# One stage in place of three: experts, overflow branch and combination of a mixture-of-experts kernel

## The chip, the cores and the metric

The kernel runs on one core of a Trainium2 chip. The metric is the device time of one execution in microseconds (us); the kernel before took 1305.73 us in the median of three runs (1301.58 to 1308.01). PE is TensorE (PEld its weight loads), DVE is VectorE, ACT is ScalarE, POOL is GpSimd and SP is SyncE. A name with a q behind it (ACTq, POOLq) is the instruction queue of that engine: branches, semaphores, and DMAs that it issues.

## The reference, cut to what matters

One encoder block for 1024 tokens of width 1024: an attention and convolution mixer, and behind it a mixture of 32 experts. Each token picks one of 4 groups and in it the two best of 8 experts. All is float32. The end of it is what the change is about:

```python
def hierarchical_moe(h, w_rg, b_rg, w_re, b_re, w_gate, w_up, w_down):
    ...                                    # top-1 group, top-2 experts, weights of the two
    def expert_block(args):
        xb, e = args
        return (jax.nn.silu(xb @ w_gate[e]) * (xb @ w_up[e])) @ w_down[e]
    ybuf = lax.map(expert_block, ...)
    y = ybuf[dest] * sw[:, None].astype(h.dtype)
    return jax.ops.segment_sum(y, stok, num_segments=n_tok)
...
        h = h + ffn.reshape(bsz, L, D_MODEL)
    out = rmsnorm(h, final_norm)
    return out[:, N_META:]
```

## The kernel before, in words

The kernel is a row of stages. Each is an `nc.Block()`: every engine runs its own list of instructions in it, and at its end all five engines drain and meet before any of them goes into the next stage (a trace shows these as DRAIN and EVENT_SEMAPHORE at the line of the `with`). Within a stage the engines meet only at semaphores that the code names. The first stages (constants, mixers, output projection with router) end near 660 us; they also scatter each token's normalized row by its `slot_of` into `xrows` in DRAM, one block of 96 rows per expert. Three stages follow.

**`experts(..., "m", NE // 2, ...)`** (L1172, stage at L1280) goes through the 32 experts, two in a pass, in a loop of 15 passes (L1250) with a prologue and a closing step. Per expert SP loads six units of weights of 1 MB (L1309), ACT copies each into a rounded high part `wh` (L1350), DVE subtracts to get the low part `wl` (L1476), and PE multiplies in three passes per product (`three_passes`, L129 to L131). At the end of an expert ACT copies the result from PSUM to `ys` (`y_out`, L1360) and issues its store into `yrows` in DRAM (L1362), which counts up `stored[0]` or `stored[1]`. Behind the loop each engine loads `over_pairs` into a register (L1253): the number of pairs of extra blocks for experts with more than 96 rows. In the closing step ACT waits for all stores at its end, and then the stage's meeting follows.

**`experts(..., "x", None, ...)`** is the same function for these extra blocks. Each engine's code stands in `eng.If(n > 0)` (the branch is at L1257); with these inputs n is 0, and no instruction of the body is in the trace: the engines jump over it and meet at the same line L1280 once more.

**`combine`** (L1583, stage at L1595) has buffers of its own. POOL gathers for each of 8 tiles of 128 tokens the two experts' rows from `yrows` into `y[t][0]` and `y[t][1]`: 16 indirect DMAs of 512 KB (L1600). SP loads `final_norm` to all partitions (L1607, 512 KB). Per tile, DVE adds the two weighted rows to the residual stream `c.mx` (L1641, two instructions), ACT squares and sums and makes the reciprocal root (L1623 to L1627), DVE scales by it and by the gain (L1633), and SP stores the tile (L1610). The order on DVE is written out: sum of tile t, then `finish(t - 1)`. Its first instruction waits for the gain. Four result buffers rotate. At its start ACT loads the table for logarithm and exponential (L1616).

Of the kernel before, what the change touches and what calls it, by code (L numbers as in the profile page):

```python
# [13 lines left out]
F32 = mybir.dt.float32  # L14
F32R = mybir.dt.float32r
BF16 = mybir.dt.bfloat16
I32 = mybir.dt.int32
# [1154 lines left out]
def experts(c, nc, tag, pairs, block0, w_gate, w_up, w_down):  # L1172
# [5 lines left out]
    with ExitStack() as ctx:  # L1178
# [17 lines left out]
        f = lambda name, shape, dt=F32: c.sb(ctx, tag + "_" + name, shape, dt)  # L1196
        over, onee, pairs_f, fits = f("over", [P, NE, NB_LESS]), f("onee", [P, NE]), f("pairs_f", [P, 1]), f("fits", [P, OVB // 2 + 1])
        if dynamic:
            NB = OVB + 1
            row_i, row_f = f("row_i", [P, BLK], I32), f("row_f", [P, BLK])  # L1200
            block_i, block_f = f("block_i", [P, NB], I32), f("block_f", [P, NB])
            lane_i, lane = f("lane_i", [P, 1], I32), f("lane", [P, 1])
            pick = f("pick", [P, NT, NE])
            ovs, full, isov, blk, row, slot, old = (f(n, [P, 2, NT]) for n in ("ovs", "full", "isov", "blk", "row", "slot", "old"))
            passes = f("passes", [P, 2 * NT, NB_LESS])
            in_row = f("in_row", [P, 2 * NT, BLK], BF16)
            in_block = f("in_block", [P, 2 * NT, NB])
            token_lane, token_tile = f("token_lane", [P, 2 * NT, NB], BF16), f("token_tile", [P, 2 * NT, NB], BF16)
            tokens = f("tokens", [BLK, NB])
            row_tokens = f("row_tokens", [BLK, NB], I32)  # L1210
            ovcmp = f("ovcmp", [P, OVB, NE])
            ove_f = f("ove_f", [P, OVB])
            over_expert = f("over_expert", [1, 1 + OVB], I32)
            p_lane, p_tile = px[:, 0:BANK], px[:, BANK:2 * BANK]
        S = {n: c.sem(f"{tag}_{n}") for n in ("w_hi", "w_lo", "unit_used", "x_turned", "x_hi", "x_lo",
                                              "silu_done", "h_done", "h_turned", "h_hi", "h_lo",
                                              "y_copied", "ids_ready", "counted", "made", "placed", "collected", "listed", "own", "passed")}
        raw_in = [c.sem(f"{tag}_raw_in{j}") for j in range(UNITS)] if dynamic else c.raw_in
        gathered = [c.sem(f"{tag}_gathered{s}") for s in range(2)]
        stored = [c.sem(f"{tag}_stored{s}") for s in range(2)]  # L1220


        def tiles4(ap):
            return ap.rearrange("p (b n) -> p b n", n=4 * BLK)

        def banks4(ap):
            return ap.rearrange("p (b n) -> p b n", n=BANK)[:, :, 0:4 * BLK]
# [5 lines left out]
        FIRST, INNER, CLOSING = (2, 0, -4)  # L1233
        GATE, UP, DOWN = (0, 1), (2, 3), (4, 5)

        def kinds(shift):
            return {FIRST: GATE + UP, INNER: GATE + UP + DOWN, CLOSING: DOWN}[shift]

        def rounds(eng, step, lists=lambda eng: None):

            def prologue():
                step(0, 0, 0, FIRST)
                step(0, 1, 1, INNER)

            def inner(i):
                for u in range(2):
                    step(i, u, i * 2 + u, INNER)
            if not dynamic:
                prologue()
                with eng.Fori(1, pairs) as i:  # L1250
                    inner(i)
                eng.wait_ge(S["counted"], 2)
                c.more[eng] = eng.value_load(c.over_pairs[0:1, 0:1], min_val=0, max_val=OVB // 2)  # L1253
                step(pairs, 0, pairs * 2, CLOSING)
                return
            n = c.more[eng]
            with eng.If(n > 0):  # L1257
                lists(eng)
                prologue()
                with eng.If(n > 1):  # L1260
                    with eng.Fori(1, n) as i:
                        inner(i)
                with eng.Else():
                    eng.nop()
                step(n, 0, n * 2, CLOSING)
            with eng.Else():
                eng.nop()

        def split(N, j):

            return N * UNITS + (UNITS + j + 1)

        def used(N, kind, shift=INNER):

            return N * UNITS + (RING + kind + shift + 1)

        def shift_of(N):
            return FIRST if isinstance(N, int) and N == 0 else INNER

        with nc.Block() as block:  # L1280
            @block.sync
            def _(sp):
                def load_x(k, slot):
                    sp.dma_start(xg[slot][:], c.xrows[bass.ds(k * BLK, BLK), :]).then_inc(gathered[slot], 16)

                def lists(sp):
                    sp.wait_ge(S["listed"], 1)

                def step(i, u, N, shift):
                    if dynamic:  # L1290
                        e, behind = (None if drop else sp.value_load(over_expert[0:1, bass.ds(at, 1)], min_val=0, max_val=NE - 1)
                                     for at, drop in ((N + 1, shift == CLOSING), (N, shift == FIRST)))
                    else:
                        e, behind = N, N - 1
                        if shift == FIRST:

                            for s in range(2):
                                sp.wait_ge(c.scattered[s], 16 * NT)
                            load_x(0, 0)
                            load_x(1, 1)  # L1300
                    for kind in kinds(shift):
                        j = kind + shift
                        if not dynamic and (shift == FIRST or (isinstance(N, int) and N == 1 and j < 2)):
                            continue
                        if not (shift == FIRST or (isinstance(N, int) and N == 1 and j < 2)):

                            sp.wait_ge(S["w_lo"], split(N, j - UNITS))
                        to, src = unit(raw[j], kind, behind if kind in DOWN else e, w_gate, w_up, w_down)
                        sp.dma_start(to, src).then_inc(raw_in[j], 16)  # L1309
                rounds(sp, step, lists)  # L1310

            @block.gpsimd
            def _(pool):
                def gather(slot, column, n):
                    nc.gpsimd.tensor_copy(ids[slot][:], row_tokens[:, column]).then_inc(S["ids_ready"], 1)
                    wait_apart(pool, S["ids_ready"], n, S["passed"])
                    nc.gpsimd.indirect_dma_start(out=xg[slot][:], out_offset=None, in_=c.z2rows[:, :],
                                                 in_offset=bass.IndirectOffsetOnAxis(ap=ids[slot][:, 0:1], axis=0)
                                                 ).then_inc(gathered[slot], 16)

                def lists(pool):
                    nc.gpsimd.iota(row_i[:], pattern=[[1, BLK]], base=0, channel_multiplier=0)
                    nc.gpsimd.iota(block_i[:], pattern=[[1, NB]], base=0, channel_multiplier=0)
                    nc.gpsimd.iota(lane_i[:], pattern=[[0, 1]], base=0, channel_multiplier=1).then_inc(S["made"], 1)
                    pool.wait_ge(S["listed"], 1)

                def step(i, u, N, shift):
                    if not dynamic:
                        if shift == CLOSING:
                            for s in range(2):  # L1330
                                pool.wait_ge(gathered[s], i * 16 + 16)
                        return
                    if shift == FIRST:
                        gather(0, slice(0, 1), 1)
                    if shift == CLOSING:
                        pool.wait_ge(gathered[0], i * 16 + 16)
                        return

                    pool.wait_ge(S["x_turned"], N + 1)
                    gather(1 - u, bass.ds(N + 1, 1), N + 2)  # L1340
                rounds(pool, step, lists)

            @block.scalar
            def _(act):
                def high(N, u, j):
                    s = (UNITS * u + j) % RING
# [17 lines left out]
                def step(i, u, N, shift):  # L1364
                    if shift != CLOSING:
                        for kind in GATE:
                            high(N, u, kind + shift)
# [348 lines left out]
```

## Time and profile before

| what | us |
|---|---|
| median of three runs (1301.58 to 1308.01) | 1305.73 |
| the profiled execution's own time | 1303.58 |
| its span, first to last instruction | 1301.7 |
| PE, DVE, ACT, POOL busy in the span | 1159.6, 888.3, 738.4, 80.0 |

Stamps in the rows are us from the span's start. A row of the timeline gives start, duration, engine, line, operation, output and inputs, and in square brackets how long the engine was idle before it and what released it. A row of one line's instructions gives the count, the duration in ns (least, median, most), and the first and last start. "DMA to landing" is the time from the issuing instruction's start to the arrival of the transfer's semaphore. The mean granted clock of PE over the span was 0.963.

### The profile page before, as it was taken

The numbers are of one execution on the slowest core, as the hardware profiler recorded it, in microseconds if no ns is written. First come the engines' busy times: TensorE is split into PE (matmuls) and PEld (weight loads), VectorE is DVE, ScalarE is ACT, GpSimd is POOL, SyncE is SP. The second block draws the span as 40 slices with busy tenths as digits, with TensorE's granted clock in tenths as the row PEclk, the third lists the DMA queues.
The fourth block names the chain that finished last, engine by engine and source line by source line (L and its number), as shares of the span: only waits on it lengthen the run. The fifth ranks groups of instructions, "written<-read, shape, count | busy, mean of one in ns | idle before, by whom it ended". The sixth has DMA issues, their size and how long they took to land. (4 is left out here: it accounts for less than half of the span.)

```text
span 1301.7 us, 17793 instructions
## 1 busy us (share of the span) xinstructions
PE 1159.6 (89%) x6109; PEld 907.0 (70%) x6109; DVE 888.3 (68%) x1117; ACT 738.4 (57%) x882; POOL 80.0 (6%) x135
## 2 busy tenths in 40 slices
PE   5999999999999997799849999999999999999930
PEld 3888788779878885588736666766666766667620
DVE  7345635543563454666668889888898888988828
ACT  7344444453444434523247777777777777777714
POOL 0011011011010000011200000000000000000013
PEclk9999999999999998899969999999999999999975
DMA  6145353355341000584359999999999999999838
GB/s 181 50 114 123 81 129 81 89 122 120 89 98 40 17 18 1 200 322 159 150 202 377 383 393 392 404 395 388 390 395 398 400 390 392 390 397 400 316 97 333
DMA packets 86215, 306.31 MB, mean 235 GB/s; under 512 B 14664, under 2 KB 39240, under 8 KB 61600
## 3 DMA queue, kind: packets, MB, share of 16 engines
q1 hardware_dynamic: 67680, 241.83, 49.1%
q0 software_dynamic: 11328, 38.80, 10.8%
q10 hardware_dynamic: 7168, 25.17, 5.8%
q8 instruction: 22, 0.36, 0.1%
q14 instruction: 17, 0.14, 0.0%
HBM read 254.36 MB, written 51.41 MB: 235 GB/s over the span
## 5 line engine op out<-in xcount | busy, mean ns | idle before, releaser
L1476 DVE TENSOR_TENSOR m_wl<-raw,m_wh 128x2048 fp32r<-128x2048 f32 x192 | 437.2, 2289 | 74.8 <-ACT m_wh L1350 72.3
L1350 ACT ACTIVATE m_wh<-raw 128x2048 fp32r<-128x2048 f32 x192 | 367.9, 1918 | 130.1 <-PE m_py L131 50.6
L129 PE MATMUL m_pg<-m_wh,m_xh 128*96 128x512 f32 x256 | 104.2, 407 | 6.6 <-DVE m_xl L1480 5.3
L143 PE MATMUL a_pj<-zh,a_wh 128*128 128x348 f32 (+1 forms) x416 | 107.5, 355 | 0.5 <-DVE a_wl L495 0.5
L143 PE MATMUL a_pj<-zl,a_wh 128*128 128x348 f32 (+1 forms) x416 | 107.6, 355 | 0.0
L143 PE MATMUL a_pj<-zh,a_wl 128*128 128x348 f32 (+1 forms) x416 | 106.4, 352 | 0.0
L129 PE MATMUL m_py<-m_wh,m_hh 128*96 128x512 f32 x256 | 102.5, 401 | 2.3 <-DVE m_hl L1505 2.3
L129 PE MATMUL m_pu<-m_wh,m_xh 128*96 128x512 f32 x256 | 102.7, 401 | 0.0
L131 PE MATMUL m_pg<-m_wh,m_xl 128*96 128x512 f32 x256 | 101.7, 397 | 0.0
L130 PE MATMUL m_pg<-m_wl,m_xh 128*96 128x512 f32 x256 | 101.3, 396 | 0.0
L131 PE MATMUL m_pu<-m_wh,m_xl 128*96 128x512 f32 x256 | 101.2, 395 | 0.0
L130 PE MATMUL m_py<-m_wl,m_hh 128*96 128x512 f32 x256 | 101.0, 394 | 0.0
L131 PE MATMUL m_py<-m_wh,m_hl 128*96 128x512 f32 x256 | 100.6, 393 | 0.0
L130 PE MATMUL m_pu<-m_wl,m_xh 128*96 128x512 f32 x256 | 100.4, 392 | 0.0
L610 DVE TENSOR_TENSOR a_ptl<-a_pt,a_pth 128x512 fp32r<-128x512 f32 (+2 forms) x96 | 53.5, 557 | 63.7 <-ACT a_pth L451 45.9
L451 ACT ACTIVATE a_pth<-a_pt 128x512 fp32r<-128x512 f32 (+2 forms) x96 | 47.2, 491 | 80.0 <-PE a_pt L820 61.0
L143 PEld LDWEIGHTS a_pj<-zl,a_wh 128*128 128x128 f32 x416 | 70.1, 189 | 5.1 <-issue 1.4
L143 PEld LDWEIGHTS a_pj<-zh,a_wl 128*128 128x128 f32 x416 | 69.7, 189 | 4.1
L143 PEld LDWEIGHTS a_pj<-zh,a_wh 128*128 128x128 f32 x416 | 69.5, 190 | 4.4 <-DVE a_wl L495 0.8
L590 DVE CUSTOM_DVE_ANT_0 a_tp<-a_s,a_cb 128x144 f32<-128x144 f32 (+3 forms) x64 | 49.3, 771 | 32.4 <-PE a_s L690 27.6
L129 PEld LDWEIGHTS m_pg<-m_wh,m_xh 128*96 128x96 f32 x256 | 41.6, 163 | 36.3 <-issue 14.9
L820 PE MATMUL a_pt<-ident,a_tp 128*128 128x128 f32 x288 | 50.0, 283 | 15.3 <-DVE a_ptl L610 15.2
(241 smaller groups left out, 2107.1 us busy)
## 6 DMA issues: line engine op xcount, KB each, us to landing
raw<-in_w_gate_dram SPq DMA_DIRECT2D x64, 1024.0 KB, 9.6
raw<-in_w_up_dram SPq DMA_DIRECT2D x64, 1024.0 KB, 8.9
raw<-in_w_down_dram SPq DMA_DIRECT2D x64, 1024.0 KB, 8.2
xrows<-a_kl POOLq DMA_DIRECT2D x51, 256.0 KB, 4.9
a_raw<-in_w_in_dram SPq DMA_DIRECT2D x24, 512.0 KB, 4.0
m_xg<-xrows ACTq DMA_DIRECT2D x32, 384.0 KB, 8.1
yrows<-m_ys ACTq DMA_DIRECT2D x32, 384.0 KB, 6.9
yrows<-a_kl POOLq DMA_DIRECT2D x33, 256.0 KB, 4.9
```

The lines of the kernel that those rows point to most:

```text
L129: nc.tensor.matmul(out, xh, wh, start=first, stop=False)
L130: nc.tensor.matmul(out, xh, wl, start=False, stop=False)
L131: return nc.tensor.matmul(out, xl, wh, start=False, stop=last)
L143: mm = nc.tensor.matmul(out, w[:, k, 0:m], z[:, k, at:at + n], start=n_pass == 0, stop=n_pass == PASSES - 1)
L451: ins = nc.scalar.activation(pth[:, tiles[0]:tiles[-1] + 1, cols], pt[:, 0:len(tiles) * P].rearrange("p (t q) -> p t q", q=P), ACT.Copy)
L590: link(nc.vector.tensor_tensor_reduce(tp[s % 2][:, 0:w], s3[:, 0:w], cb[:, 0:w], 1.0, NEG, ALU.add, ALU.max, top[:, s:s + 1]))
L610: ins = nc.vector.tensor_tensor(ptl[:, kt, cols], pt[:, 0:len(tiles) * P].rearrange("p (t q) -> p t q", q=P), pth[:, kt, cols].bitcast(F32 ...
L820: mm = nc.tensor.transpose(pt[:, at:at + P], tp[r % 2][:, META + kt * P:META + (kt + 1) * P], c.ident[:])
L1350: nc.scalar.activation(wh[s][:], raw[j][:], ACT.Copy).then_inc(S["w_hi"], 1)
L1476: nc.vector.tensor_tensor(wl[s][:], raw[j][:], wh[s][:].bitcast(F32), ALU.subtract).then_inc(S["w_lo"], 1)
```

## The change

The three blocks become one: `experts` and `combine` no longer open a block but return five functions, one per engine, and `program` calls main, more and end one behind the other in each engine's list. In detail:

- The overflow call takes the main call's buffers and PSUM tiles (`c.shared`) in place of its own under the same names.
- All SBUF tiles of the experts are allocated in one `stage`, which is closed before `combine` allocates; so `y`, `res` and the small sums lie at addresses that the experts' tiles had. `final_gain` (4 KB per partition) has a place of its own, allocated ahead of the stage.
- ACT's wait for its stores at the end of the closing step stays in the overflow call alone. In its place POOL waits for `c.stored` (both at 16 + 16·16) ahead of the first gather, and each engine does at the start of the overflow body. At the end of that body each engine waits for `ended`.
- SP issues the load of `final_gain` right behind its part of the experts.

```diff
-def experts(c, nc, tag, pairs, block0, w_gate, w_up, w_down):
+def experts(c, nc, ctx, tag, pairs, block0, w_gate, w_up, w_down):
...
-    with ExitStack() as ctx:
+    if not dynamic:
         wh = [c.sb(ctx, f"{tag}_wh{s}", [P, UNIT], F32R) for s in range(RING)]
...
+        c.shared = wh, wl, xg, xh, xl, ids, act_g, hid, hh, hl, ys, pg, pu, px, phid, py, p_tot
+    else:
+        wh, wl, xg, xh, xl, ids, act_g, hid, hh, hl, ys, pg, pu, px, phid, py, p_tot = c.shared
...
+    if not dynamic:
+        c.stored, c.all_stored = stored, 16 + 16 * pairs
...
         with eng.If(n > 0):
+            for u in range(2):
+                eng.wait_ge(c.stored[u], c.all_stored)
             lists(eng)
...
             step(n, 0, n * 2, CLOSING)
+            eng.wait_ge(S["ended"], 1)
...
-        with nc.Block() as block:
-            @block.sync
-            def _(sp):
+    def block_sp(sp):
...
                     if shift == CLOSING:
                         y_out(i - 1, 1, N - 1, used(N, DOWN[1], shift))
-                        for u in range(2):
-                            wait_apart(act, stored[u], i * 16 + 16, S["passed"])
+                if dynamic:
+                    for u in range(2):
+                        wait_apart(act, stored[u], i * 16 + 16, S["passed"])
+                    act.sem_inc(S["ended"], 1)
...
+    return block_sp, block_pool, block_act, block_dve, block_pe
...
-def combine(c, nc, final_norm, out):
+def combine(c, nc, ctx, final_norm, out):
...
-        gain = c.sb(ctx, "e_gain", [P, D], F32)
...
+    def sum_pool(pool):
+        for u in range(2):
+            pool.wait_ge(c.stored[u], c.all_stored)
         for t in range(NT):
             for j in range(2):
                 nc.gpsimd.indirect_dma_start(
...
+    def sum_sp(sp):
+        sp.dma_start(c.final_gain[:], final_norm[:].partition_broadcast(P)).then_inc(S["gain_in"], 16)
...
+    return sum_sp, sum_pool, sum_act, sum_dve, None
...
-        experts(c, nc, "m", NE // 2, 0, w_gate, w_up, w_down)
-        experts(c, nc, "x", None, NE, w_gate, w_up, w_down)
-        combine(c, nc, final_norm, out)
+        c.final_gain = c.sb(ctx, "final_gain", [P, D], F32)
+        stage = ExitStack()
+        main = experts(c, nc, stage, "m", NE // 2, 0, w_gate, w_up, w_down)
+        more = experts(c, nc, stage, "x", None, NE, w_gate, w_up, w_down)
+        stage.close()
+        end = combine(c, nc, ctx, final_norm, out)
+        with nc.Block() as block:
+            @block.sync
+            def _(sp):
+                main[0](sp)
+                more[0](sp)
+                end[0](sp)
...
+            @block.tensor
+            def _(pe):
+                main[4](pe)
+                more[4](pe)
```

## Rows read from the trace of the kernel before

**Rows 1.** Windows: length, busy us of five engines, PE clock, DMA share, GB/s.
```profile
1230.00:1235.00 5.00, 5.00 (x25) 3.56 (x24) 4.90 (x3) 4.36 (x4) 0.00 (x0) 1.00 0.14 58
1255.00:1260.00 5.00, 0.00 (x0) 0.00 (x0) 0.00 (x0) 0.00 (x0) 0.00 (x0) 0.50 0.05 11
1265.00:1290.00 25.00, 0.00 (x0) 0.00 (x0) 22.12 (x18) 9.88 (x24) 13.43 (x13) 0.50 0.98 370
```

**Rows 2.** Chain of waits in order of time (start, us, what).
```profile
1278.77 11.67 DMA e_y<-yrows,slot_of
```

**Rows 3.** Timeline from the last store to the second sum.
```profile
1251.88 0.33 ACTq L1362 DMA_DIRECT2D yrows<-m_ys  x1
1260.60 0.34 SPq L1607 DMA_DIRECT2D e_gain<-in_final_norm_dram  x1
1260.60 1.28 ACT L1616 ACT_TABLE_LOAD   x1 [8.75 <-PEq L1280]
1261.35 0.99 POOL L1600 DMA_INDIRECT e_y<-yrows,slot_of  x1 [603.30 <-PEq L1595]
...
1266.33 1.33 DVE L1641 SCALAR_TENSOR_TENSOR e_y<-e_y,weight,mx 128x1024 f32<-128x1024 f32 x1 [21.40 <-DMA e_y<-yrows,slot_of]
...
1268.69 1.28 DVE L1641 SCALAR_TENSOR_TENSOR e_y<-e_y,weight,e_y 128x1024 f32<-128x1024 f32 x1 [1.03 <-DMA e_y<-yrows,slot_of]
```

**Rows 4.** Line L1362, window 1251 to 1256: the last store.
```profile
DMA to landing us min/median/max: 3.0/3.0/3.0
```

**Rows 5.** Line L1280, window 1254 to 1261: the two meetings.
```profile
L1280 ACTq DRAIN  x2: 14/47/80, 1255.0 to 1255.8; - x2
...
L1280 PEldq DRAIN  x1: 72/72/72, 1260.3 to 1260.3; - x1
```

**Rows 6.** Line L1257: the branch over the overflow body.
```profile
L1257 PEldq COMPARE_BRANCH  x1: 4173/4173/4173, 1256.1 to 1256.1; - x1
```

**Rows 7.** Timeline near 655 us: an index write on DVE and the scatter behind it.
```profile
655.39 0.16 DVE L1057 TENSOR_TENSOR slot_of<-r_slot,r_spare 128x2 int32<-128x2 f32 x1
...
655.83 0.96 POOL L964 DMA_INDIRECT xrows<-o_z,slot_of  x1 [8.09 <-DVE slot_of L1057]
```

**Rows 8.** DMA queues (packets, MB, share) in windows 1261.5:1263.5, 1264:1267, 1268:1273, 657.25:657.5.
```profile
q1 hardware_dynamic: 130, 0.50, 81.1%
q0 software_dynamic: 3, 0.01, 4.3%
...
q0 software_dynamic: 229, 0.85, 90.1%
...
q0 software_dynamic: 540, 1.95, 100.8%
...
q0 software_dynamic: 15, 0.06, 61.1%
```

**Rows 9.** Line L1600, the gathers at 1261.35 and 1262.64; tile e_gain.
```profile
DMA to landing us min/median/max: 4.9/4.9/4.9
...
DMA to landing us min/median/max: 6.0/6.0/6.0
...
DMA to landing us min/median/max: 3.9/3.9/3.9
```

**Rows 10.** Groups by line, DVE, window 1262 to 1302.
```profile
L1641 DVE SCALAR_TENSOR_TENSOR e_y<-e_y,weight,mx 128x1024 f32<-128x1024 f32 x8 | 10.3, 1286 | 21.4 <-DMA e_y<-yrows,slot_of 21.4
L1641 DVE SCALAR_TENSOR_TENSOR e_y<-e_y,weight,e_y 128x1024 f32<-128x1024 f32 x8 | 10.3, 1284 | 2.0 <-DMA e_y<-yrows,slot_of 1.4
L1633 DVE SCALAR_TENSOR_TENSOR e_res<-e_y,e_rs,e_gain 128x1024 f32<-128x1024 f32 x8 | 10.2, 1278 | 0.6 <-ACT e_rs L1627 0.6
```

**Rows 11.** Line L1309, window 1222 to 1223: the last weight unit.
```profile
L1309 SPq DMA_DIRECT2D raw<-in_w_down_dram x1: 339/339/339, 1222.5 to 1222.5; - x1
...
DMA to landing us min/median/max: 9.6/9.6/9.6
```

**Rows 12.** Line L1250: the loop's return branches.
```profile
L1250 PEldq COMPARE_BRANCH  x15: 76/207/221, 735.4 to 1238.1; - x15
```

More of the change, by code:

```diff
@@ L1195, in experts @@
         p_tot = c.ps(ctx, tag + "_p_tot", [P, BANK])
[L1196 to L1245, printed above, removed]
-                for u in range(2):
[L1247 to L1250, printed above, removed]
-                    inner(i)
[L1252 to L1265, printed above, removed]
@@ new lines, in experts @@
+        c.shared = wh, wl, xg, xh, xl, ids, act_g, hid, hh, hl, ys, pg, pu, px, phid, py, p_tot
+    else:
+        wh, wl, xg, xh, xl, ids, act_g, hid, hh, hl, ys, pg, pu, px, phid, py, p_tot = c.shared
+    f = lambda name, shape, dt=F32: c.sb(ctx, tag + "_" + name, shape, dt)
+    over, onee, pairs_f, fits = f("over", [P, NE, NB_LESS]), f("onee", [P, NE]), f("pairs_f", [P, 1]), f("fits", [P, OVB // 2 + 1])
+    if dynamic:
+        NB = OVB + 1
+        row_i, row_f = f("row_i", [P, BLK], I32), f("row_f", [P, BLK])
+        block_i, block_f = f("block_i", [P, NB], I32), f("block_f", [P, NB])
+        lane_i, lane = f("lane_i", [P, 1], I32), f("lane", [P, 1])
+        pick = f("pick", [P, NT, NE])
+        ovs, full, isov, blk, row, slot, old = (f(n, [P, 2, NT]) for n in ("ovs", "full", "isov", "blk", "row", "slot", "old"))
+        passes = f("passes", [P, 2 * NT, NB_LESS])
+        in_row = f("in_row", [P, 2 * NT, BLK], BF16)
+        in_block = f("in_block", [P, 2 * NT, NB])
+        token_lane, token_tile = f("token_lane", [P, 2 * NT, NB], BF16), f("token_tile", [P, 2 * NT, NB], BF16)
+        tokens = f("tokens", [BLK, NB])
+        row_tokens = f("row_tokens", [BLK, NB], I32)
+        ovcmp = f("ovcmp", [P, OVB, NE])
+        ove_f = f("ove_f", [P, OVB])
+        over_expert = f("over_expert", [1, 1 + OVB], I32)
+        p_lane, p_tile = px[:, 0:BANK], px[:, BANK:2 * BANK]
@@ new lines, in experts @@
+    S = {n: c.sem(f"{tag}_{n}") for n in ("w_hi", "w_lo", "unit_used", "x_turned", "x_hi", "x_lo",
+                                          "silu_done", "h_done", "h_turned", "h_hi", "h_lo",
+                                          "y_copied", "ids_ready", "counted", "made", "placed", "collected", "listed", "ended", "own", "passed")}
+    raw_in = [c.sem(f"{tag}_raw_in{j}") for j in range(UNITS)] if dynamic else c.raw_in
+    gathered = [c.sem(f"{tag}_gathered{s}") for s in range(2)]
+    stored = [c.sem(f"{tag}_stored{s}") for s in range(2)]
@@ new lines, in experts, with tiles4, banks4, kinds @@
+    if not dynamic:
+        c.stored, c.all_stored = stored, 16 + 16 * pairs
+    def tiles4(ap):
+        return ap.rearrange("p (b n) -> p b n", n=4 * BLK)
+    def banks4(ap):
+        return ap.rearrange("p (b n) -> p b n", n=BANK)[:, :, 0:4 * BLK]
+    FIRST, INNER, CLOSING = (2, 0, -4)
+    GATE, UP, DOWN = (0, 1), (2, 3), (4, 5)
+    def kinds(shift):
+        return {FIRST: GATE + UP, INNER: GATE + UP + DOWN, CLOSING: DOWN}[shift]
+    def rounds(eng, step, lists=lambda eng: None):
+        def prologue():
+            step(0, 0, 0, FIRST)
+            step(0, 1, 1, INNER)
+        def inner(i):
+            for u in range(2):
+                step(i, u, i * 2 + u, INNER)
+        if not dynamic:
+            prologue()
+            with eng.Fori(1, pairs) as i:
+                inner(i)
+            eng.wait_ge(S["counted"], 2)
+            c.more[eng] = eng.value_load(c.over_pairs[0:1, 0:1], min_val=0, max_val=OVB // 2)
+            step(pairs, 0, pairs * 2, CLOSING)
+            return
+        n = c.more[eng]
+        with eng.If(n > 0):
+            for u in range(2):
+                eng.wait_ge(c.stored[u], c.all_stored)
+            lists(eng)
+            prologue()
+            with eng.If(n > 1):
+                with eng.Fori(1, n) as i:
+                    inner(i)
@@ new lines, in rounds, with split, used, shift_of @@
+            step(n, 0, n * 2, CLOSING)
+            eng.wait_ge(S["ended"], 1)
+        with eng.Else():
+            eng.nop()
+    def split(N, j):
+        return N * UNITS + (UNITS + j + 1)
+    def used(N, kind, shift=INNER):
+        return N * UNITS + (RING + kind + shift + 1)
+    def shift_of(N):
+        return FIRST if isinstance(N, int) and N == 0 else INNER
+    def block_sp(sp):
+        def load_x(k, slot):
+            sp.dma_start(xg[slot][:], c.xrows[bass.ds(k * BLK, BLK), :]).then_inc(gathered[slot], 16)
+        def lists(sp):
+            sp.wait_ge(S["listed"], 1)
+        def step(i, u, N, shift):
+            if dynamic:
+                e, behind = (None if drop else sp.value_load(over_expert[0:1, bass.ds(at, 1)], min_val=0, max_val=NE - 1)
+                             for at, drop in ((N + 1, shift == CLOSING), (N, shift == FIRST)))
+            else:
+                e, behind = N, N - 1
+                if shift == FIRST:
+                    for s in range(2):
+                        sp.wait_ge(c.scattered[s], 16 * NT)
+                    load_x(0, 0)
+                    load_x(1, 1)
+            for kind in kinds(shift):
+                j = kind + shift
+                if not dynamic and (shift == FIRST or (isinstance(N, int) and N == 1 and j < 2)):
+                    continue
+                if not (shift == FIRST or (isinstance(N, int) and N == 1 and j < 2)):
+                    sp.wait_ge(S["w_lo"], split(N, j - UNITS))
+                to, src = unit(raw[j], kind, behind if kind in DOWN else e, w_gate, w_up, w_down)
+                sp.dma_start(to, src).then_inc(raw_in[j], 16)
+        rounds(sp, step, lists)
@@ new lines, in block_pool, with gather, lists, step @@
+    def block_pool(pool):
+        def gather(slot, column, n):
+            nc.gpsimd.tensor_copy(ids[slot][:], row_tokens[:, column]).then_inc(S["ids_ready"], 1)
+            wait_apart(pool, S["ids_ready"], n, S["passed"])
+            nc.gpsimd.indirect_dma_start(out=xg[slot][:], out_offset=None, in_=c.z2rows[:, :],
+                                         in_offset=bass.IndirectOffsetOnAxis(ap=ids[slot][:, 0:1], axis=0)
+                                         ).then_inc(gathered[slot], 16)
+        def lists(pool):
+            nc.gpsimd.iota(row_i[:], pattern=[[1, BLK]], base=0, channel_multiplier=0)
+            nc.gpsimd.iota(block_i[:], pattern=[[1, NB]], base=0, channel_multiplier=0)
+            nc.gpsimd.iota(lane_i[:], pattern=[[0, 1]], base=0, channel_multiplier=1).then_inc(S["made"], 1)
+            pool.wait_ge(S["listed"], 1)
+        def step(i, u, N, shift):
+            if not dynamic:
+                if shift == CLOSING:
+                    for s in range(2):
+                        pool.wait_ge(gathered[s], i * 16 + 16)
+                return
+            if shift == FIRST:
+                gather(0, slice(0, 1), 1)
+            if shift == CLOSING:
+                pool.wait_ge(gathered[0], i * 16 + 16)
+                return
+            pool.wait_ge(S["x_turned"], N + 1)
+            gather(1 - u, bass.ds(N + 1, 1), N + 2)
+        rounds(pool, step, lists)
@@ L1689, in program, with _ @@
         c.more = {}
[L1690 to L1692 removed]
+        c.final_gain = c.sb(ctx, "final_gain", [P, D], F32)
[10 more added lines that the diff above has]
+                end[0](sp)
+            @block.gpsimd
+            def _(pool):
+                main[1](pool)
+                more[1](pool)
+                end[1](pool)
+            @block.scalar
+            def _(act):
+                main[2](act)
+                more[2](act)
+                end[2](act)
+            @block.vector
+            def _(dve):
+                main[3](dve)
+                more[3](dve)
+                end[3](dve)
+            @block.tensor
+            def _(pe):
+                main[4](pe)
+                more[4](pe)
 _INS = ["x", "meta_tokens", "attn_norm", "w_in", "b_forget", "conv_w", "mix_norm", "w_out", "ffn_norm", "w_router_group",
```

582 lines of the change are left out of this document (257 added, 325 removed).

## The prediction

> **What bounds the kernel now.** I read the page's 40 slices first: PE is near its full share up to the last slices and idle in the very last, so the change, which touches only what lies behind and between the last three stages, has to be read from the tail. The windows show it: from 1255 to 1260 no engine computes and DMA is at 0.05; from 1265 to 1290 DMA is at 0.98 and DVE at 22.12 of 25 us [rows 1]. The timeline then gives the dead stretch its edges: the last expert's store is issued at 1251.88 and the first gather begins only at 1261.35 [rows 3]. That store lands 3.0 us after its issue [rows 4], at 1254.88. So 6.47 us pass in which the data is in DRAM and nobody fetches it.
>
> What fills them is in the rows of the stage's line: the meeting behind the main experts is about 1255.0, and at the second one, of the empty overflow stage, ACT drains at 1255.8, but PE only at 1260.3 [rows 5]. PE's branch over the overflow body alone takes 4.173 us [rows 6]; it ends at 1260.27. All wait for an engine that has nothing to do in the combination. PE's drain ends near 1260.4, and POOL needs another 0.95 us from there to its first gather.
>
> Behind that the tail is bound twice. DVE has 24 instructions of about 1.28 us [rows 10], about 30.7 us, and DMA is full; the chain of waits that ended last goes through the gathers, and 11.67 us of it is a gather that was issued at 1278.77 and queued behind others [rows 2]. DVE waits for DMA ahead of the first sum (21.4 us), and once it runs 1.4 us in all, 1.03 of them before the second sum [rows 3, 10]. Both chains begin with the first gather, so a shift of it shifts the end.
>
> **The change part by part.**
>
> *The meetings go.* POOL's own wait for both stores remains, and the store's landing releases it. POOL's loop has no work of its own in the main stage, and its jump over the overflow body comes before that wait, beside PE's last passes: hidden; were it as slow as PE's 4.173 us, it would still end long before 1254.88. What a wake of POOL costs the scatter shows: DVE's index write ends at 655.55 and the scatter begins at 655.83, 0.28 us later [rows 7]. The first gather then begins at 1254.88 + 0.28 = 1255.16 in place of 1261.35: **6.19 us** earlier. From below: POOL needs the 0.95 us that it took after the meeting, 6.47 - 0.95 = 5.5 us; from above: it needs nothing, 6.5 us. I take 6.19, since the scatter is the same operation behind a single wait.
>
> The Trainium skill (Runtime: NRT & Kernel Launch, section Instruction fetch mechanics) says that a taken branch whose target lies outside the part of the code that the sequencer holds stalls until that part is fetched by DMA; PE's 4.173 us agree, the other engines' short branches neither confirm nor contradict it. By it the jumps stay in the changed kernel; only their cover is new.
>
> *Where the jumps go.* PE's lies behind its last product and holds up nobody but the end, 40 us later. SP's comes after its last weight load (1222.5, [rows 11]), DVE's after its last split, both before POOL's release. ACT's is the latest: behind the store's issue, 1251.88 + 0.33 = 1252.21. With its table load of 1.28 us [rows 3] and even with PE's 4.173 us, ACT is ready at 1257.7; its first square needs DVE's second sum, in the new time 1268.69 + 1.28 - 6.9, about 1263. Cost nothing; without that cover the excess over 5 us would come on the path.
>
> *The gain's load moves.* Before, SP issues 0.5 MB at 1260.60 [rows 3], and it takes 3.9 us [rows 9] of the DMA engines just when the gathers want them: from 1261.5 to 1263.5 its queue has 81.1% of the engines, the gathers' three packets [rows 8]. So gathered data begins to flow at 1263.5, 2.15 us after the first gather's start. The scatter, with the engines free, begins at 657.25, 1.42 us after its start at 655.83 [rows 7, 8]. I take the difference, **0.73 us**, as the second gain. In the changed kernel the load stands behind the last weight unit, issued at 1222.5 and landed 9.6 us later [rows 11], about 1232. Its 0.5 MB queue behind those weights, and from 1230 to 1235 DMA has 0.86 of its time free [rows 1]: hidden; if it went ahead of the last units, these would be later by about 1.3 us (0.5 MB at the rate of [rows 8], 1.95 MB in 5 us), in a stretch in which PE is busy in all 5 us.
>
> Bounds of this term: nothing, if the gathers don't start faster with the engines free, and 1.6 us, if the slow start of the gathers is the gain's doing too. They move 229 packets in the first 3 us, but 540 in 5 us later [rows 8]: 76 against 108 per us, that is 3 x (108 - 76)/108 = 0.9 us, and 0.73 + 0.9 = 1.6.
>
> *What is late next.* DMA stays full for the same 16 gathers and the stores among them, and DVE's 24 instructions are the same; both move as a whole. The second sum, which starts 7.34 us after the first gather [rows 3], follows the landing of the second gather (6.0 us, [rows 9]), and it comes earlier by whatever DMA begins earlier.
>
> *Other edits at nothing.* The overflow's shared tiles and its waits stand in a body that isn't run. The combination's tiles over the weights' need no new wait: the last reader of the weights, PE, is done before the last store is even copied. ACT's dropped wait held only the meeting. The stage's tiles lie 4 KB per partition higher; no row shows a cost of an address, and I take none (the rival below has the price of a slower loop).
>
> **Sum.** 6.19 + 0.73 = 6.9 us. Profiled execution: span 1301.7 to 1294.8; its own time 1303.58 to 1296.7. That execution lies 2.15 us under the median of the runs; on the median the forecast is 1305.73 - 6.9 = **1298.8 us**.
>
> **The rivals.**
>
> 1. *Only the meetings count.* The gathers' slow start is their own, and the gain's load was hidden in it: 5.5 to 6.2 us, 5.9 as a middle: 1299.8. For it: the first gather landed after 4.9 us, the later ones after 6.0 [rows 9], so the one nearest to the gain was not the slowest. Against: the engines' 81.1% [rows 8].
>
> 2. *The gathers start at full rate.* 6.19 + 1.6 = 7.8 us: 1297.9. For it: the later 108 packets per us. Against: the rate stays low until 1267, 3 us after the gain has gone. The Trainium skill (DMA: Bandwidth & Descriptors, section on the anatomy of one SWDGE DMA) fits a transfer as 2.0 us plus its bytes at 436 GB/s, by which an estimate for 512 KB is 3.2 us; the trace has 4.9 us and more for a gather here [rows 9], so it doesn't agree as long as the queue is shared.
>
> 3. *The change does not do what it says.* Something other than the meeting holds the first gather until about 1260, so at most 1 us is won: about 1305. For it, nothing but that no row shows POOL waiting for a store; against it, that the wait is met at 1254.88 and POOL's code is run up to it by then.
>
> 4. *Slower: the loop's return branches fetch code.* Place: PE's return at L1250, 15 times, in the stretch where PE is the bound. It takes 76 to 221 ns now [rows 12]; a jump that isn't held costs 4.173 us [rows 6]. If the joined stage shifts the loop so that its beginning is no longer held, each return costs some 4.0 us more, 15 x 4.0 = 60: 1305.73 + 60 - 6.9 = 1359. It decides from two returns of 15 on (2 x 4.0 > 6.9). Against it: the loop's body has the same instructions as before, and what stands ahead of it in the stage is unchanged. By the rule of the Trainium skill named above (Runtime: NRT & Kernel Launch, Instruction fetch mechanics) such a return would stall just so; the 207 ns median agrees only with code that is held.
>
> **How the numbers follow.** Chances: forecast 0.55, rival 1 0.24, rival 2 0.10, rival 3 0.06, rival 4 0.05. A measurement of this kernel tells about 0.5%, 6.5 us, from no change, and the three runs alone spread over 6.4 us; so a gain of 6.9 lands above or below that line about equally often. Faster by over 0.5%: about half of the forecast's share (0.29), four in ten of rival 1 (0.10), two thirds of rival 2 (0.07): with a little of the rest 0.48. Slower by over 0.5%: rival 4 and a trace of rival 3, 0.06. The remaining 0.46 is within. The range: the costs alone give 1297.9 to 1300.2 (7.8 and 5.5 us); the runs of before lie from 4.15 below to 2.3 above their median, which makes 1293.8 to 1302.5, and toward rival 3 I reach to 1304.5.
>
> **What would show it.** In the profile of the changed kernel: the first gather within 0.6 us of the last store's landing, and no second meeting ahead of it (right), or about 5 us behind it (rival 3). The gain's load issued near 1223 and landed before 1240. The second sum starts 6.6 us after the first gather (forecast), 7.3 (rival 1) or 5.7 (rival 2). PE's long branch stands beside the last store, and nobody waits for it. The loop's returns stay near 0.2 us on PE (else rival 4), and DVE's 24 instructions still take 1.28 us each. The prediction is wrong if the stretch before 1250 changes its length by more than 2 us, or if the stretch from the first gather to the end, 40.35 us now, grows.

## The result, and the profile after

| | kernel before | changed kernel |
|---|---|---|
| median of 18 runs, us | 1304.39 (1301.18 to 1309.34) | 1299.55 (1295.52 to 1302.23) |
| ratio | 1 | 0.9961, 95% interval 0.995 to 0.9971 |
| profiled execution, own time and span, us | 1303.58, 1301.7 | 1299.05, 1297.1 |

The ratio stands for 5.1 us less (3.8 to 6.5): faster, by less than 0.5%. The forecast was 1298.8 and a gain of 6.9, which lies outside that interval.

The timeline of the changed kernel, from the last store to the fourth sum, to be held against [rows 3]:

```profile
1252.91 0.33 ACTq L1368 DMA_DIRECT2D yrows<-m_ys  x1
1253.83 1.28 ACT L1621 ACT_TABLE_LOAD   x1 [0.95 <-ACT m_ys L1366]
1256.77 0.99 POOL L1607 DMA_INDIRECT e_y<-yrows,slot_of  x1 [599.73 <-DMA yrows<-m_ys]
...
1261.12 1.28 DVE L1645 SCALAR_TENSOR_TENSOR e_y<-e_y,weight,mx 128x1024 f32<-128x1024 f32 x1 [16.56 <-DMA e_y<-yrows,slot_of]
1263.57 1.28 DVE L1645 SCALAR_TENSOR_TENSOR e_y<-e_y,weight,e_y 128x1024 f32<-128x1024 f32 x1 [1.17 <-DMA e_y<-yrows,slot_of]
...
1266.92 1.28 DVE L1645 SCALAR_TENSOR_TENSOR e_y<-e_y,weight,e_y 128x1024 f32<-128x1024 f32 x1 [0.83 <-DMA e_y<-yrows,slot_of]
```

The first gather now waits for the store and for nothing else: the releaser in its brackets is `yrows<-m_ys`, where it was an engine's meeting. The store lands 3.0 us after its issue as in [rows 4], at 1255.91; the gather begins at 1256.77. The gap is 0.86 us; it was 6.47. The table load, which stood behind the meeting, is done before the gap begins.

The branch over the overflow body, which was one row of 4.173 us in front of everyone [rows 6]:

```profile
L1263 DVEq COMPARE_BRANCH  x1: 56/56/56, 1244.7 to 1244.7; - x1
L1263 PEldq COMPARE_BRANCH  x1: 3371/3371/3371, 1247.9 to 1247.9; - x1
L1263 ACTq COMPARE_BRANCH  x1: 54/54/54, 1253.3 to 1253.3; - x1
```

PE still pays 3.371 us for it, but from 1247.9, while its last products are in flight, and nobody waits.

The span fell by 4.6 us. Read off the two timelines, that is: 0.37 less up to the last split of hidden rows (1244.37 and 1244.00), 1.40 more from there to the last store's issue (7.51 and 8.91), nothing in the store's landing, 5.61 less in the gap, and 0.02 less from the first gather to the end of the span (40.35 and 40.33): -0.37 + 1.40 - 5.61 - 0.02 = -4.60. So the gap gave 5.6 us, the tail behind it gave nothing, and a stretch that the change was not thought to touch took 1.4 back. What that stretch shows is PE's first products after its last pause, in the changed kernel

```profile
1244.61 0.74 PE L129 MATMUL m_py<-m_wh,m_hh 128*96 128x512 f32 x1 [2.33 <-DVE m_hl L1512]
1245.15 0.63 PE L130 MATMUL m_py<-m_wl,m_hh 128*96 128x512 f32 x1
```

and in the one before:

```profile
1244.98 0.47 PE L129 MATMUL m_py<-m_wh,m_hh 128*96 128x512 f32 x1 [2.33 <-DVE m_hl L1505]
1245.29 0.39 PE L130 MATMUL m_py<-m_wl,m_hh 128*96 128x512 f32 x1
```

Both come after the same pause of 2.33 us, but the second product starts 0.54 us behind the first in the changed kernel and 0.31 us in the one before. Windows of the changed kernel (length, five engines, PE clock, DMA share, GB/s) show the granted clock at its lower level, 1.2 GHz.

```profile
1244.00:1246.00 2.00, 1.39 (x3) 0.95 (x4) 0.56 (x1) 0.00 (x0) 0.00 (x0) 0.57 0.58 170
1246.00:1247.00 1.00, 1.00 (x4) 0.69 (x3) 0.00 (x0) 0.00 (x0) 0.00 (x0) 0.50 0.02 8
```

It is back at 2.4 GHz before 1248. The loop itself did not change: the costliest groups, DVE's 192 splits of 2289 ns and ACT's of 1918, have the same durations in both pages.

### The profile page after: what moved, and what is told of

The parts are those of the page before. It is cut to its first block and busy times, and to the rows that moved or that the text cites. A ratio compares the mean times of both kernels' runs of the same rounds, so it can differ in the third digit from the quotient of the medians.

```text
span 1297.1 us, 17769 instructions
## 1 busy us (share of the span) xinstructions
PE 1160.9 (89%) x6109; PEld 907.2 (70%) x6109; DVE 888.4 (68%) x1117; ACT 738.7 (57%) x882; POOL 80.3 (6%) x135
## 5 line engine op out<-in xcount | busy, mean ns | idle before, releaser
L1483 DVE TENSOR_TENSOR m_wl<-raw,m_wh 128x2048 fp32r<-128x2048 f32 x192 | 437.2, 2289 | 75.4 <-ACT m_wh L1356 73.1
L1356 ACT ACTIVATE m_wh<-raw 128x2048 fp32r<-128x2048 f32 x192 | 367.8, 1918 | 130.0 <-PE m_py L131 50.7
```

Of the source, the lines that this page charges most:

```text
L1356: nc.scalar.activation(wh[s][:], raw[j][:], ACT.Copy).then_inc(S["w_hi"], 1)
L1483: nc.vector.tensor_tensor(wl[s][:], raw[j][:], wh[s][:].bitcast(F32), ALU.subtract).then_inc(S["w_lo"], 1)
```

## The experiments

Twelve runs followed: seven new kernels, and second or third profiles of the kernel before, the changed kernel and two of the seven. This table has, for every profile, the stretches that the argument is about, in us: from the start of the last split of hidden rows (on DVE) to the issue of the last store; from there to its landing; from the landing to the first gather; from the first gather to the end of the span; and their sum. All are read from the timelines and the landings as above; the profile gives landings to a tenth of a us, so a gap is known to about that. The sums are 56.94 on average in the two profiles of the kernel before and 53.86 in the three of the changed one, 3.1 us apart, while the medians of 18 runs are 4.84 apart: single profiles tell which stretch moved, not the mean of the time.

| kernel | split to store | landing | gap | gather to end | sum |
|---|---|---|---|---|---|
| before | 7.51 | 3.0 | 6.47 | 40.35 | 57.33 |
| before, again | 7.51 | 3.0 | 5.78 | 40.25 | 56.54 |
| before, gain early | 7.51 | 3.0 | 7.54 | 40.41 | 58.46 |
| before, no overflow stage | 7.52 | 3.0 | 1.10 | 40.28 | 51.90 |
| the same, again | 7.51 | 3.0 | 1.08 | 40.35 | 51.94 |
| changed | 8.91 | 3.0 | 0.86 | 40.33 | 53.10 |
| changed, again | 9.08 | 3.6 | 0.82 | 41.02 | 54.52 |
| changed, third | 7.53 | 4.3 | 0.84 | 41.28 | 53.95 |
| changed, meeting kept | 9.07 | 3.1 | 0.84 | 41.86 | 54.87 |
| changed, gain late | 7.52 | 3.0 | 0.90 | 40.35 | 51.77 |
| the same, again | 7.51 | 3.0 | 0.84 | 41.28 | 52.63 |
| changed, last wait on gather | 9.07 | 3.0 | 0.25 | 42.06 | 54.38 |
| the same, pause filled | 7.51 | 3.0 | 0.30 | 40.90 | 51.71 |
| the same, and gain late | 7.51 | 3.0 | 0.26 | 40.67 | 51.44 |

### What the 5.6 us were: the meeting or the engine that was late to it

The kernel before, without the overflow stage (which does nothing with these inputs, and is needed with others):

```diff
         experts(c, nc, "m", NE // 2, 0, w_gate, w_up, w_down)
-        experts(c, nc, "x", None, NE, w_gate, w_up, w_down)
         combine(c, nc, final_norm, out)
```

> The kernel before with the overflow stage left out (its body is never run with these inputs); the main experts' meeting and the combination's own stage stay. Read: the gap from the last store's landing to the first gather's start, 6.47 us before and 0.87 us after the change. Theory A (the gain is PE's 4.173 us branch over the overflow body, met by all at the second meeting): the gap falls to 1.0 to 1.3 us, since 5.3 us lie between the two meetings, and the time falls by about 5.3 us. Rival B (two meetings, each with about the same price): half of the 5.6 us goes, the gap is near 3.7 us, the time falls by 2.8 us.

```profile
1251.32 0.33 ACTq L1362 DMA_DIRECT2D yrows<-m_ys  x1
...
1255.42 0.99 POOL L1600 DMA_INDIRECT e_y<-yrows,slot_of  x1 [598.13 <-PEq L1595]
```

Landing at 1254.32, gather at 1255.42: a gap of 1.10, and the gather still waits for a meeting. Ratio 0.9948 (0.993 to 0.9966). A second profile of it, with

> The kernel before without the overflow stage, second profile (a kernel with stages apart and the gain's load at the first gathers). Gap 1.1 us as in the first; 7.5 us from the last split to the store if the fall of the clock belongs to joined kernels; first gather to the end 40.2 to 40.4 if the late gain keeps the tail short.

had 1.08 and 0.9947 (0.9929 to 0.9965). So Theory A holds and Rival B falls: the one meeting that is left behind the landing is worth 1.10 - 0.86 = 0.24 us against the joined stage. The other 5.37 us of the 5.6 go with the overflow stage, but not all of it is PE's branch. That takes 4.17; the rest, 1.2 us, passes ahead of it, since the branch starts at 1256.1 [rows 6] and the store has landed at 1254.88. In these 1.2 us lie the main experts' meeting and PE's way from it to the branch; behind the branch's end at 1260.27 the first gather follows after 1.08 us, as it follows the landing after 1.10 here.

The counterpart, the changed kernel with a meeting put back ahead of the combination:

```diff
-                end[0](sp)
...
+        with nc.Block() as block:
+            @block.sync
+            def _(sp):
+                end[0](sp)
...
```

> The changed kernel with a meeting of all engines put back ahead of the combination, behind the joined experts and overflow code; the jumps over the overflow body are run ahead of it, with no meeting between. Theory A: PE's long branch ends before or near the last store's landing, so the meeting costs 0.3 us at most: gap 0.9 to 1.2 us, time as the changed kernel (0.996 of before). Rival B: the meeting costs some 2.8 us: gap near 3.7 us, ratio near 0.998.

Gap 0.84, as in the changed kernel. No engine waits for the store ahead of this meeting, so it is over before the landing and costs the gap nothing: ACT's table load behind it starts at 1254.25, and the store lands at 1256.10. It also holds back the gain's load, which stands behind the meeting here: issued at 1254.24, landed 4.7 us later, 2.0 us into the gathers. Ratio 0.9968 (0.9955 to 0.998): not told apart from the changed kernel. Its profile was longer elsewhere, in the tail (41.86) and ahead of the store (9.07); both come back below.

The kernel before once more:

> The kernel before once more, for a second profile: the gap from the last landing to the first gather stays at 6.5 us or near it (PE's branch is fetched anew in each execution; with the gain loaded early it was 7.5), and 7.5 us from the last split to the store if the fall of the clock belongs to the joined kernels; in about half of the profiles 8.9 if it is chance.

```profile
L1257 ACTq COMPARE_BRANCH  x1: 54/54/54, 1255.3 to 1255.3; - x1
L1257 DVEq COMPARE_BRANCH  x1: 56/56/56, 1255.9 to 1255.9; - x1
L1257 PEldq COMPARE_BRANCH  x1: 3643/3643/3643, 1255.9 to 1255.9; - x1
```

Against 6.47, its gap was 5.78, 0.69 shorter, and PE's branch 0.53 shorter (3.643 against 4.173). With the gain early (next) the branch took 5.237 and the gap 7.54. The gap less the branch is 2.30, 2.14 and 2.30: it follows the branch. So the reading of [rows 5, 6], that all wait for this branch, stands.

### The gain's load

The kernel before, with the gain loaded behind the last weights and nothing else changed:

```diff
                         sp.dma_start(to, src).then_inc(raw_in[j], 16)
                 rounds(sp, step, lists)
+                if not dynamic:
+                    sp.dma_start(c.final_gain[:], c.final_norm[:].partition_broadcast(P)).then_inc(c.gain_in, 16)
```

> The kernel before, with the gain loaded by SP behind the last weight unit into a place of its own, all stages and meetings kept. Theory C (the prediction's second term): the gathers have the DMA engines alone, from the first gather's start to the end of the span falls from 40.35 us by 0.5 to 0.7, and the time with it. Rival D (the gathers' slow start is their own and what is won at the second sum is waited for again): the second sum comes 0.5 us earlier than 7.34 us after the first gather, DVE then waits 0.5 us more for gathers, and the stretch to the end stays at 40.3 to 40.4 us.

```profile
1266.30 1.28 DVE L1642 SCALAR_TENSOR_TENSOR e_y<-e_y,weight,e_y 128x1024 f32<-128x1024 f32 x1 [0.60 <-DMA e_y<-yrows,slot_of]
1268.90 1.28 DVE L1642 SCALAR_TENSOR_TENSOR e_y<-e_y,weight,mx 128x1024 f32<-128x1024 f32 x1 [1.31 <-DMA e_y<-yrows,slot_of]
```

The first gather began at 1259.99, so the second sum came 6.31 us after it in place of 7.34: 1.03 earlier, twice the 0.5 that was expected. But the next sum then waited 1.31 us for its own gather, and the end came after 40.41. Ratio 0.9991 (0.9976 to 1.0006): no change. Rival D holds.

The reverse, the changed kernel with the load held back until the last store has landed:

```diff
     def sum_sp(sp):
+        for u in range(2):
+            sp.wait_ge(c.stored[u], c.all_stored)
         sp.dma_start(c.final_gain[:], final_norm[:].partition_broadcast(P)).then_inc(S["gain_in"], 16)
```

> The changed kernel with the gain's load held back until the last store has landed, so that it meets the first gathers as it did before. Theory C (the load costs the tail 0.5 to 0.7 us): first gather to the end 0.5 us or more above the changed kernel's 40.33. Rival D (what it takes from the first gathers is waited for later anyway): the second sum comes 7.2 to 7.4 us after the first gather in place of 6.8, the end within 0.2 us of 40.33, apart from the spread of the gathers' own issue. Gap 0.86 us. It is also one more joined kernel for the fall of the clock.

Second sum after 7.51 us, end after 40.35 (40.33 in the changed kernel's first profile): Rival D again. Ratio 0.9959 (0.9944 to 0.9973), the changed kernel's own. By now four profiles with the gain at the gathers stood at 40.25 to 40.35, and six with it ahead of them at 40.33 to 42.06. That an early gain makes the tail longer was a new theory, and it got its test:

> The changed kernel with the gain held back to the last landing, second profile. First gather to the end 40.2 to 40.4 again if it is the gain's place, anything up to 42.1 if it is chance. From the last split to the store 8.9 to 9.1 us if the joined stage brings the fall of the clock, and the 7.5 of the first profile was the exception.

41.28 us: with the late gain too. Ratio 0.9967 (0.9955 to 0.998). Over all profiles the median is 40.35 with the late gain (seven, one at 40.67 and one at 41.28) and 40.96 with the early one (six; the kernel with the meeting kept, 41.86, has its gain in between). The gain's place gives the tail nothing; that its early load costs some tenths stays open.

Sorted another way, the table divides more sharply. All five profiles with stages apart have tails of 40.25 to 40.41, among them the one with the gain early; the nine with the joined stage have 40.33 to 42.06, seven of them over 40.6. So the joined stage itself is a rival for the long tails, and a likelier one than the gain's place. It was seen only afterwards, no experiment was made for it, and no cause is known.

What it is that the tail waits for shows in the changed kernel's DMA queue, in the window 1259 to 1262 (packets, MB, share), the first 3 us in which gathered data flows:

```profile
q0 software_dynamic: 221, 0.82, 90.0%
```

221 packets, where the kernel before had 229 with the gain just gone [rows 8]. The gathers start as slowly with no other queue beside them, so that the slow start is their own. The longest tail also shows waits for gathers: in the kernel with 42.06 us DVE waits once more in the middle, for a gather of the fourth tile,

```profile
1276.85 1.28 DVE L1645 SCALAR_TENSOR_TENSOR e_y<-e_y,weight,e_y 128x1024 f32<-128x1024 f32 x1 [1.68 <-DMA e_y<-yrows,slot_of]
```

and POOL's issues of the fifth to seventh gather took 1.32, 1.92 and 1.95 us there, where most take 0.95. The kernel before has one such issue, of 1.88 us. Why some issues take twice as long, and more of them in one execution than in another, was not found.

### POOL's wake

In the changed kernel the two waits of `sum_pool` do not both go with the gather. One is an instruction of its own:

```profile
L1604 POOLq EVENT_SEMAPHORE  x1: 17/17/17, 1255.9 to 1255.9; - x1
```

It is the one for the last store, since it ends with its landing; the gather starts about 0.9 us behind it. The experiment swaps them:

```diff
-        for u in range(2):
-            pool.wait_ge(c.stored[u], c.all_stored)
+        wait_apart(pool, c.stored[0], c.all_stored, S["passed"])
+        pool.wait_ge(c.stored[1], c.all_stored)
```

> The changed kernel with POOL's two waits in another order: the wait for the store that landed long before stands by itself, the wait for the last store is the one that the first gather's own instruction carries. Theory E (a wait that stands ahead as an instruction of its own delays the gather, one carried by the gather doesn't): the gap from landing to first gather falls from 0.87 to 0.3 us. Rival F (a gather's first issue behind any long wait for a DMA takes 0.8 us): the gap stays at 0.8 to 0.9 us. The time changes by 0.6 us at most, under what it can tell.

```profile
1254.19 0.33 ACTq L1368 DMA_DIRECT2D yrows<-m_ys  x1
...
1257.44 0.99 POOL L1607 DMA_INDIRECT e_y<-yrows,slot_of  x1 [599.94 <-DMA yrows<-m_ys]
```

Landing at 1257.19, gather at 1257.44: 0.25, near the scatter's 0.28 [rows 7]. Theory E holds, Rival F falls. The time, 0.9958 (0.9946 to 0.997), can't tell 0.6 us, and this profile had the longest tail of all.

### PE's clock behind the last pause

The fall of the clock was in the first three profiles of joined kernels and in none of the three with stages apart. Two more profiles of the changed kernel,

> The changed kernel once more, for a second profile. If joining the stages brings the fall of PE's clock in the last product (three joined kernels of three had it, none of the three with stages apart): 8.9 to 9.1 us from the last split of the hidden rows to the last store's issue. If that was chance: 7.5 us in about half of such profiles. The stretch from the first gather to the end: 40.3 us if the 41.9 and 42.1 of two joined variants were chance or their own, 41.5 and more if the joined kernels have it in common.

> The changed kernel, third profile. If the fall of PE's clock at the last product comes with the joined stage: 8.9 to 9.1 us from the last split to the store; so far four of five joined kernels with the pause open, none of four with stages apart. If it is chance: either. First gather to the end 40.3 to 42.1, by Rival I no different from kernels with the late gain; by the theory that an early gain makes the tail longer, above 40.5.

gave 9.08 and 7.53 us from split to store, and the two of the late gain 7.52 and 7.51. So the count is four of seven joined kernels with the pause open, and none of five with stages apart. The joined stage does not bring it each time; whether it makes it likelier, twelve profiles don't settle. PE's own list ahead of the pause is the same in both kernels. Ratios of the two, 0.9956 (0.9941 to 0.9971) and 0.9969 (0.9951 to 0.9988), are those of the changed kernel.

With the pause filled (on top of the last wait on the gather):

```diff
                 mm.then_inc(S["h_turned"], 1)
+                if shift == CLOSING and not dynamic:
+                    for k in range(2):
+                        nc.tensor.matmul(pg[:], c.ident[:, 0:BLK], c.mx[:, k, 0:BANK], start=True, stop=True)
```

> The changed kernel with the last wait on the gather itself, and with two extra products of 512 columns on PE (identity by the residual stream, into a PSUM tile that is free by then and never read) in the 2.33 us pause ahead of the last expert's down product. Theory G (PE's granted clock falls after that pause and makes the last product 1.4 us longer, 8.9 to 9.1 us from the last split to the store, in place of 7.5): the clock stays up, the stretch is 7.5 us, and the time falls by about 1.4 us under the changed kernel, 0.6 more for the shorter gap: ratio to the kernel before near 0.9945. Rival H (the clock falls for a reason that the pause has nothing to do with): 8.9 us again, ratio 0.996.

```profile
1243.51 1.88 PE L1571 MATMUL m_pg<-mx,ident 128*96 128x512 f32 x4
1246.00 0.47 PE L129 MATMUL m_py<-m_wh,m_hh 128*96 128x512 f32 x1 [0.61 <-DVE m_hl L1512]
```

The pause is 0.61 us, the products run at full rate, 7.51 to the store. That agrees with Theory G, but three open pauses of seven did as well. Ratio 0.9952 (0.9935 to 0.9969).

Last, all three together, the last wait on the gather, the pause filled and the gain late:

> The changed kernel with the three things that profiles spoke for: the last wait on the gather itself (gap 0.3 us), the pause on PE filled (7.5 us from the last split to the store), and the gain's load held back to the last landing (first gather to the end 40.3 us in the four profiles that had it there, 40.3 to 42.1 in the six with the gain early). Theory: gap 0.3, 7.5 and 40.3 to 40.5 together, 0.6 + 1.0 + 0.8 = 2.4 us under the changed kernel on average, ratio to the kernel before 0.9945. Rival I (the gain's place has nothing to do with the tail's length, the four short ones were chance): the tail is anywhere from 40.3 to 42.1, ratio 0.995 to 0.997.

Gap 0.26, 7.51 and 40.67: the shortest sum of all that can run every input, 51.44 against 53.10 to 54.52 in the changed kernel's three profiles. The time, 1297.86 in the median and 0.9954 (0.994 to 0.9968), is faster than the kernel before and can't be told from the changed kernel's 0.9961.

## Why the prediction was right or wrong

- **The likeliest case.** The time, 1298.8 for 1299.55, came out near, but by rival 1: the gap gave 5.6 us of its 5.5 to 6.2, and the tail nothing. The sum of 6.9 was too large. That the time came out so near is partly luck: the base of three runs, 1305.73, lay 1.3 us above the median of 18, and so made up for much of the excess.
- **The first term, 6.19 us: mis-sized.** What it was made of was right: PE's branch, met by all, goes off the path, and stays in the changed kernel's three profiles with 3.371 to 4.913 us, under cover. The Trainium skill's rule (Runtime: NRT & Kernel Launch, section Instruction fetch mechanics), a stall until the target is fetched, agrees with the trace in part. In the kernel before, during the branch's 4.173 us, only the two queues of instructions move data, five packets; but the last of them ends within 1.2 us of the branch's start, and what fills the other 3 us is not shown. The wake of POOL was taken as 0.28 us from the scatter. It took 0.86, because the last store's wait is not carried by the gather but stands ahead of it; the bound that was drawn from the meeting (0.95) was the nearer row. The scatter's number is right for a gather that carries its wait (0.25).
- **The second term, 0.73 us: failed.** The step from an earlier second sum to an earlier end is the one that doesn't hold. The second sum did come earlier, 6.80 us after the gather in place of 7.34 and nearer the forecast's 6.6 than rival 1's 7.3, and DVE then waited 0.83 us two sums later, where it had not waited before. The prediction had named DMA as the second bound of the tail; with DMA full either way, an earlier start of DVE buys a later wait.
- **The slow start of the gathers** (rival 2) is their own, as 221 packets against 229 show. The estimate by the Trainium skill's page DMA: Bandwidth & Descriptors, section on the anatomy of one SWDGE DMA, 3.2 us for 512 KB, doesn't agree with the 4.2 us of the first gather either, now that no other queue but the gathers' own is busy; the scatter's 3.3 us does.
- **The jumps at no cost.** They hold up no engine. One thing near them stays open: the last store landed after 3.0 us in all five profiles with stages apart, after 3.0, 3.6 and 4.3 in the changed kernel's three, and after 3.0 or 3.1 in the six other joined ones. In the changed kernel's third profile, the queues between the store's issue and its landing (packets, MB, share) were:

```profile
q10 hardware_dynamic: 112, 0.39, 30.9%
q8 instruction: 1, 0.02, 2.2%
q14 instruction: 1, 0.01, 0.5%
```

  Two fetches of instructions lie beside the store, but PE's branch had ended by 1249.67, just behind the store's issue at 1249.58. The same two fetches lie beside the store in the first profile with the gain late and in the one with the pause filled, and there it landed after 3.0 us. So the fetches alone don't explain the delay. The three joined profiles with landings of 3.1, 3.6 and 4.3 us are those with PE's longest branches, 4.713 to 4.913 us against 3.371 to 3.901 in the six others; whether one cause slows both stays open.
- **The two signs of being wrong.** The tail was not to grow from 40.35 us. It did not in the first profile (40.33), but it did in the other two, 41.02 and 41.28: the tail, which the prediction had moving as a whole, does not do so in every execution. The stretch before 1250 was to stay within 2 us. The last store's issue moved by +1.03 in the first profile, but by +2.18 and -2.30 in the others; as it lies as early as 1249.07 with stages apart, one profile of each kernel can't show a change of 2 us there. The clock's fall in this stretch was not among the rivals, and in the changed kernel's three profiles it and the store's landing gave back 1.0 and 0.6 us on average, the tail another 0.6.
- **Rival 4** (returns that fetch code) did not come: PE's 15 returns take 208 ns in the median, 207 before, and the loop's groups have their old durations. **Rival 3** neither.

## What to carry to other kernels

A meeting of all engines can cost little by itself (0.24 us for the one that could be read apart here); it costs what the latest engine is late, so look in its rows for the one that drains last, and take that engine's work, here a jump over code that isn't run, off the path. Behind such a gap, an earlier start gains only as far as the bound of the next stretch lets it: here, with DMA full, what a transfer taken out of the beginning gave was waited for later. And a single wait that releases a critical instruction should be the one which that instruction carries; for an indirect DMA that was 0.6 us of the gap here, too little for the time to show.

## What the runs showed of the hardware that was not expected

- PE's branch over the same overflow body took anything from 3.371 to 5.237 us; the branch of the same line took 45 to 56 ns on the other four engines.
- A wait in an instruction of its own ahead of an indirect DMA: 0.82 to 0.90 us from landing to start; carried by the DMA: 0.25 to 0.30.
- PE's clock fell to 1.2 GHz behind a pause of 2.33 us in four profiles and not in eight others, and stayed there for about 3 us, for 1.4 to 1.6 us of time.
